# The long convolution of layer 1: sums and differences of steps n and 512 − n around its contractions

## The chip, the cores and the metric

The kernel runs on one core of one Trainium2 chip. The metric is the device time of one execution in microseconds (us). The core has a matrix engine (PE; the loads of its stationary operand are shown as PEld), a vector engine (DVE), a scalar engine (ACT), GpSimd (POOL) and a queue processor (SP) that issues most transfers. Everything here is float32, and every float32 matrix product shows as two passes in the trace, each with a weight load of its own.

## The reference, cut to what matters

The model has two layers over 512 steps of 1024 features. Layer 0 mixes the steps by attention and gating, layer 1 by a long convolution ("hyena"); each is followed by a residual and a mixture of experts that gathers rows of a big table. The part that matters here is the long convolution of layer 1:

```python
def long_conv(v, k2):
    L = v.shape[1]
    vf = jnp.fft.rfft(v.astype(F32), n=2 * L, axis=1)
    kf = jnp.fft.rfft(k2, n=2 * L, axis=0)
    y = jnp.fft.irfft(vf * kf[None], n=2 * L, axis=1)[:, :L]
    return y.astype(v.dtype)
...
    x0, x1, v = jnp.split(z, 3, axis=-1)
    k2 = hyena_filter(L, w1, b1, f1, w2, b2, f2, w3)
    v = v * x1
    y = (long_conv(v, k2) + v * d_skip) * x0
    return y @ w_out
```

With L = 512 this is a transform of length 1024 of 512 steps (the other 512 are zeros), a product of two complex spectra of 513 frequencies, and 512 steps of the transform back, each for 1024 features.

## The kernel before, in words

The transforms are plain matrix products with tables of cosines and sines. The spectrum of the filter is computed at the beginning of the program and lies in memory; `hyena_project` loads it back into `k_re` and `k_im`, beside the two input tables.

`hyena_project` computes 24 tiles of 128 features by 512 steps. For each tile PE makes 8 products (L1505), ACT copies the result with its bias (L1520), and DVE makes the three-tap convolution (L1532 to L1534); in the last 8 tiles DVE then multiplies `v` by its gate (L1538), so that `v_cols` holds the features on the partitions and the 512 steps in a row. The function is a block of its own: all engines meet at its end before `convolve` begins.

`convolve` has three stages.

- *Turning.* PE turns `v_cols` into `v_rows`, 128 steps on the partitions and 1024 features in a row, in 8 groups of four 128 by 128 blocks (L1583), and ACT copies each group out of PSUM (L1613). Four PSUM banks serve in turn.
- *Forward.* 8 units: 4 tiles of 128 frequencies by 2 halves of 512 features. A unit is 8 products of 512 columns (L1594), 4 for the real part and 4 for the imaginary part, each over 128 steps. Two pairs of PSUM banks serve in turn, so PE works one unit ahead of DVE, which multiplies the unit by the filter's spectrum with four products (L1626 to L1629) and joins them in place in `k_re` and `k_im` (L1633, L1634). The column 0 of the sines holds the signs of frequency 512, and for the first tile of frequencies a copy of one partition mends it (L1637). After the four products PE may fill the pair of banks again (`spectra_used`).
- *Inverse.* After all 8 units (`spectra_multiplied`), 8 tiles k of 128 features: 8 products of 512 columns each (L1605), over the 4 tiles of frequencies, real part with cosines and imaginary part with sines. DVE adds the skip term and multiplies by the gate `x0` (L1642, L1645) into `cols`.

At the end of `convolve` all engines meet again, and PE starts the next products (L1333, with `hy_w_out`), on which the experts of layer 1 follow. The order on each engine is that of the code; nothing schedules it anew. SP issues the first half of `hy_w_out`, the tables for the inverse stage, and, after the last unit of the forward stage, the other half of `hy_w_out`, whose place in the ring holds `v_rows` until then.

Of the kernel before, what the change touches and what calls it, by code (L numbers as in the profile page):

```python
# [25 lines left out]
P = 128  # L26
D = 1024
# [31 lines left out]
FFN = 64  # L59

# [1407 lines left out]
def hyena_project(nc, m, a):  # L1468
# [3 lines left out]
    with ExitStack() as scope:  # L1472
# [7 lines left out]
        def _(sp):  # L1480
# [4 lines left out]
            sp.dma_start(m.cos_in[:], a["cos_in"].rearrange("(t p) f -> p t f", p=P)).then_inc(m.dft_landed, 16)  # L1485
            sp.dma_start(m.sin_in[:], a["sin_in"].rearrange("(t p) f -> p t f", p=P)).then_inc(m.dft_landed, 16)
# [36 lines left out]
        def _(dve):  # L1523
# [4 lines left out]
            for i in range(tiles):  # L1528
# [14 lines left out]
def convolve(nc, m, a):  # L1543

    with ExitStack() as scope:  # L1550
# [5 lines left out]
        cos_out, sin_out = sb("cos_out_sb", [P, 4, SEQ]), sb("sin_out_sb", [P, 4, SEQ])  # L1556
# [6 lines left out]

        @block.sync
# [10 lines left out]
        def _(pe):  # L1575

            for i in range(2 * TT):
# [4 lines left out]
                for k in range(4):  # L1582
                    mm = pe.transpose(m.psum[:, 4 + i % 4, k * P:(k + 1) * P], m.v_cols[:, 4 * half + k, t * P:(t + 1) * P], m.ident[:])  # L1583
                mm.then_inc(m.v_turned, 1)
            pe.wait_ge(m.v_rows_taken, 2 * TT)
            pe.wait_ge(m.dft_landed, 64)
            for i in range(8):
                ft, cols = i // 2, slice((i % 2) * HALF, (i % 2 + 1) * HALF)
# [8 lines left out]
            pe.wait_ge(m.inverse_landed, 48)  # L1597
            pe.wait_ge(m.spectra_multiplied, 8)
            for k in range(KT):
                if k >= 4:  # L1600

                    pe.wait_ge(m.y_taken, k - 3)
# [7 lines left out]
        def _(act):  # L1610
            for i in range(2 * TT):
                act.wait_ge(m.v_turned, i + 1)
                act.copy(v_rows[:, i // 2, (i % 2) * HALF:(i % 2 + 1) * HALF], m.psum[:, 4 + i % 4, :]).then_inc(m.v_rows_taken, 1)  # L1613

        @block.vector
        def _(dve):
            m.vector.mark(dve.memset(minus[:], -1.0))
            m.vector.wait(dve)
            m.vector.link(dve, dve.memset(minus[0:1, 0:1], 0.0))
            dve.wait_ge(m.spectrum_loaded, 32)  # L1620
            for i in range(8):
                ft, cols = i // 2, slice((i % 2) * HALF, (i % 2 + 1) * HALF)
# [16 lines left out]
            dve.wait_ge(m.inverse_landed, 48)  # L1639
# [8 lines left out]
def program(nc, a):  # L1648
    with ExitStack() as whole:
# [89 lines left out]
        m.spectrum_ready = sem("spectrum_ready")  # L1739
        m.spectrum_taken = sem("spectrum_taken")  # L1740
# [149 lines left out]
```

## Time and profile before

| | us |
|---|---|
| median of 3 runs | 3618.03 |
| lowest, highest | 3616.53, 3621.87 |
| the profiled execution | 3622.08 |
| its span | 3619.9 |
| turning (first transpose to first forward pass) | 2082.32 to 2089.22 |
| forward (to the first inverse pass) | 2089.22 to 2148.60 |
| inverse (to the end of DVE's last instruction, 2206.35 + 0.69) | 2148.60 to 2207.04 |

Times inside the execution are counted from the start of its span. A pass that follows another starts before that one has drained, so the length of a run of passes is their spacing times their count and one drain. "PEclk" is the granted clock as a share of 2.4 GHz: 1.00 is 2.4 GHz, 0.50 is 1.2 GHz.

### The profile page before, as it was taken

Reading aid. Unit: us, or ns where it says so; the run is one execution under the profiler, and the core shown is the slowest. Engines: PE = TensorE matmul, PEld = TensorE weight load, DVE = VectorE, ACT = ScalarE, POOL = GpSimd, SP = SyncE. Lnnn points to the kernel's source line nnn. Section 1 sums busy time; section 2 is a strip of 40 time slices with the busy share of each in tenths; the row PEclk is TensorE's granted clock in tenths of the full one; section 3 lists DMA queues with packets and bytes.
Section 4 is the critical chain, followed back from the end, with each engine's and each line's share of the span. In section 5 each row is a group of like instructions: output and inputs, shape, how many; then the busy total and the mean of one; then the engine's idle time right before and its main releaser. Section 6 shows DMA issues by size and latency. Waiting matters only on the chain. (4 is left out here: it accounts for less than half of the span.)

```text
span 3619.9 us, 30188 instructions
## 1 busy us (share of the span) xinstructions
PE 3055.4 (84%) x7788; PEld 1320.0 (36%) x7788; DVE 2214.3 (61%) x4962; ACT 1036.7 (29%) x3107; POOL 1324.3 (37%) x1112
## 2 busy tenths in 40 slices
PE   8999898899987777787769999889998777777776
PEld 2344444344433322232224444334443232223222
DVE  4320667666666766776673334766666676667667
ACT  1011532333332333333321000333333333333332
POOL 0000323444444454545530000345444545555443
PEclk9999899999999999999999999999999999999999
DMA  9911228999999999999993111899999999999997
GB/s 354 382 64 70 68 71 329 422 421 421 413 421 419 393 422 422 422 409 422 422 390 140 47 70 70 351 421 420 421 407 421 419 399 422 422 422 414 422 422 328
DMA packets 173253, 1229.93 MB, mean 340 GB/s; under 512 B 20066, under 2 KB 20834, under 8 KB 32413
## 3 DMA queue, kind: packets, MB, share of 16 engines
q0 software_dynamic: 147456, 1073.81, 71.8%
q1 hardware_dynamic: 23360, 150.65, 10.8%
q10 hardware_dynamic: 2332, 4.22, 0.3%
q8 instruction: 48, 0.79, 0.1%
q14 instruction: 57, 0.46, 0.0%
HBM read 1222.28 MB, written 6.32 MB: 339 GB/s over the span
## 5 line engine op out<-in xcount | busy, mean ns | idle before, releaser
L1435 PE MATMUL psum<-weight_ring,ctx_cols 128*128 128x512 f32 x2048 | 957.1, 611 | 244.7 <-ACT ctx_cols L1311 244.7
L1178 DVE CUSTOM_DVE_ANT_0 weight_ring<-weight_ring,xm_rows 128x1024 f32<-128x1024 f32 x512 | 624.5, 1225 | 354.4 <-DMA weight_ring<-in_peer_uv,current 314.9
L1135 POOL DMA_INDIRECT weight_ring<-in_peer_uv,current x480 | 587.0, 1223 | 644.9 <-PE psum L1435 570.0
L1435 PEld LDWEIGHTS psum<-weight_ring,ctx_cols 128*128 128x128 f32 x2048 | 377.0, 193 | 788.7 <-ACT ctx_cols L1311 399.2
L1435 PE MATMUL psum<-mod_rows,ctx_cols 128*128 128x512 f32 x1024 | 510.6, 622 | 117.5 <-ACT ctx_cols L1311 117.5
L1303 ACT ACTIVATE dots<-dots 128x2 f32<-128x2 f32 x512 | 104.1, 203 | 1698.6 <-DVE dots L1178 1698.5
L1435 PE MATMUL psum<-rows_ring,ctx_cols 128*128 128x512 f32 x1024 | 501.0, 612 | 103.4 <-ACT ctx_cols L1311 103.4
L1178 DVE CUSTOM_DVE_ANT_0 rows_ring<-rows_ring,xm_rows 128x1024 f32<-128x1024 f32 x256 | 314.2, 1227 | 226.1 <-DMA rows_ring<-in_peer_uv,current 202.3
L1178 DVE CUSTOM_DVE_ANT_0 mod_rows<-mod_rows,xm_rows 128x1024 f32<-128x1024 f32 x256 | 313.8, 1226 | 215.5 <-DMA mod_rows<-in_peer_uv,current 199.3
L1135 POOL DMA_INDIRECT mod_rows<-in_peer_uv,current x240 | 297.5, 1240 | 325.8 <-PE psum L1435 287.4
L1135 POOL DMA_INDIRECT rows_ring<-in_peer_uv,current x240 | 288.7, 1203 | 289.1 <-PE psum L1435 255.4
L1311 ACT ACTIVATE ctx_cols<-ident_sb,weights 128x128 f32<-128x128 f32 x1024 | 354.9, 393 | 16.7
L1435 PEld LDWEIGHTS psum<-mod_rows,ctx_cols 128*128 128x128 f32 x1024 | 189.8, 194 | 400.7 <-ACT ctx_cols L1311 205.8
L1435 PEld LDWEIGHTS psum<-rows_ring,ctx_cols 128*128 128x128 f32 x1024 | 191.9, 195 | 384.7 <-issue 195.9
L1306 ACT ACTIVATE weights<-dots,gates_now 128x1 f32<-128x1 f32 x1024 | 245.7, 287 | 17.1 <-ACT dots L1303 0.3
L1135 POOL DMA_INDIRECT mod_rows<-in_peer_uv,idx x16 | 18.0, 1122 | 487.0 <-DVE idx L1064 463.9
L1373 PE MATMUL psum<-cols,wq 128*128 128x384 f32 x512 | 186.0, 486 | 0.0
L1505 PE MATMUL psum<-cols,weight_ring 128*128 128x512 f32 x384 | 165.1, 592 | 0.7 <-ACT cols L610 0.7
L740 POOL TENSOR_TENSOR xm_rows<-xm_rows,window 128x896 f32<-128x896 f32 x8 | 16.6, 2092 | 390.3 <-DMA xm_rows<-in_rpb_shifted 390.3
L1373 PEld LDWEIGHTS psum<-cols,wq 128*128 128x128 f32 x512 | 97.2, 190 | 95.2 <-issue 61.3
L1333 PE MATMUL psum<-weight_ring,cols 128*128 128x512 f32 x256 | 111.3, 593 | 3.3 <-PEq L1550 2.3
L664 DVE BATCH_NORM_STATS2 gv_stats<-gate_rows 128x6 f32<-128x512 f32 x4 | 2.5, 681 | 170.8 <-PEq L495 170.8
(220 smaller groups left out, 2821.5 us busy)
## 6 DMA issues: line engine op xcount, KB each, us to landing
wq<-in_peer_wq SPq DMA_DIRECT2D x32, 1024.0 KB, 9.2
weight_ring<-in_mod_w SPq DMA_DIRECT2D x12, 2048.0 KB, 11.9
front_ring<-in_mod_w SPq DMA_DIRECT2D x12, 2048.0 KB, 11.8
weight_ring<-in_hy_w_in SPq DMA_DIRECT2D x6, 2048.0 KB, 7.4
weight_ring<-in_ab_w_in SPq DMA_DIRECT2D x5, 2048.0 KB, 7.3
weight_ring<-in_peer_uv,current POOLq DMA_INDIRECT x480, 12.3
spectrum_saved<-ctx_cols ACTq DMA_DIRECT2D x16, 256.0 KB, 8.3
weight_ring<-in_ab_w_out SPq DMA_DIRECT2D x2, 2048.0 KB, 8.0
```

Of the source, the lines that this page charges most:

```text
L664: m.vector.mark(dve.bn_stats(stats[:, t, :], m.gate_rows[:, t, HALF:D]))
L740: pool.tensor_tensor(table[:, head % 4], table[:, head % 4], mask, ALU.add).then_inc(m.table_masked, 1)
L1135: pool.indirect_dma_start(out=ring[slot], out_offset=None, in_=table, in_offset=bass.IndirectOffsetOnAxis(ap=index, axis=0)).then_inc(m.ro ...
L1178: dve.tensor_tensor_reduce(out=u, in0=u, in1=m.xm[:, t, :], scale=1.0, scalar=0.0, op0=ALU.mult, op1=ALU.add, accum_out=dots[:, n % RING:n ...
L1303: act.activation(dots[:, at:at + 2], dots[:, at:at + 2], ACT.Gelu).then_inc(m.acted_ready, 1)
L1306: act.activation(weights[:, at + j:at + j + 1], dots[:, at + j:at + j + 1], ACT.Copy, scale=gates_now[:, 2 * pair + j:2 * pair + j + 1]).t ...
L1311: last = act.activation(diagonal[:, at + j, :], m.ident[:], ACT.Copy, scale=weights[:, at + j:at + j + 1])
L1333: mm = pe.matmul(m.psum[:, 2 * (t % 2) + half, :], m.cols[:, k, t * P:(t + 1) * P], w[half][:, k, :], start=k == 0, stop=k == KT - 1)
L1373: mm = pe.matmul(m.psum[:, 4 + hp % 2, 0:3 * P], m.wq[:, hp // 2 % 2, k, hp % 2 * P:(hp % 2 + 1) * P], m.cols[:, k, P:SEQ], start=k == 0, ...
L1435: mm = pe.matmul(m.psum[:, 2 * (t % 2) + half, :], diagonal[:, slot, :], v_part[slot][:, half * HALF:(half + 1) * HALF], start=False, stop ...
L1505: mm = pe.matmul(m.psum[:, i % 4, :], w[:, k, (i % 4) * P:(i % 4 + 1) * P], m.cols[:, k, 0:SEQ], start=k == 0, stop=k == KT - 1)
```

## The change

For the steps n and 512 − n the table of one frequency holds the same value, or the same with the other sign. After the change DVE forms, at the end of the projection, the sum and the difference of the steps n and 512 − n for n = 1 to 255 (`folded`; the steps 256 and 0 stand in column 0 of the two halves). Even frequencies then need the sums for their real part and the differences for their imaginary part, odd frequencies the other way round, each over 256 steps in place of 512. The tables' columns are put into the order 0, 4, 8, ..., then 2, 6, 10, ..., then the odd ones, so that a tile of 128 frequencies is even or odd as a whole; step 0 is added to or taken from step 256 in a row of its own (`even_first`). A forward unit has 4 products instead of 8, with 2 more for frequency 512 in the two units of tile 0, and the tiles come in the order 2, 3, 0, 1. In the inverse stage PE forms, for the steps 0 to 257 only, the part that is the same at n and 512 − n and the part that changes its sign (4 products of 258 columns, one of 258 columns over a single partition for frequency 512, and 4 of 256 columns), in two PSUM banks, and DVE adds and subtracts them into the 512 steps.

```diff
 def hyena_project(nc, m, a):
...
                     m.vector.link(dve, dve.tensor_tensor(v, v, conv[:], ALU.mult))
+                    low, high = v[:, 1:FOLD], v[:, SEQ - 1:FOLD:-1]
+                    even, odd = m.folded[:, i - 2 * KT, 0:FOLD], m.folded[:, i - 2 * KT, FOLD:SEQ]
+                    m.vector.mark(dve.tensor_tensor(even[:, 1:FOLD], low, high, ALU.add))
+                    m.vector.mark(dve.tensor_tensor(odd[:, 1:FOLD], low, high, ALU.subtract))
+                    m.vector.mark(dve.tensor_copy(even[:, 0:1], v[:, FOLD:FOLD + 1]))
+                    m.vector.mark(dve.tensor_copy(odd[:, 0:1], v[:, 0:1]))
+                    m.vector.wait(dve)
...
 def convolve(nc, m, a):
+    units = [(ft, half) for ft in (2, 3, 0, 1) for half in range(2)]
...
-            sp.dma_start(cos_out[:], a["cos_out"].rearrange("(f p) t -> p f t", p=P)).then_inc(m.inverse_landed, 16)
-            sp.dma_start(sin_out[:], a["sin_out"].rearrange("(f p) t -> p f t", p=P)).then_inc(m.inverse_landed, 16)
+            sp.dma_start(sum_out[:], a["sum_out"].rearrange("(f p) t -> p f t", p=P)).then_inc(m.inverse_landed, 16)
+            sp.dma_start(difference_out[:], a["difference_out"].rearrange("(f p) t -> p f t", p=P)).then_inc(m.inverse_landed, 16)
+            sp.dma_start(top_out[:], a["top_out"]).then_inc(m.inverse_landed, 16)
...
-                for table, bank in ((m.cos_in, 2 * (i % 2)), (m.sin_in, 2 * (i % 2) + 1)):
-                    for t in range(TT):
-                        mm = pe.matmul(m.psum[:, bank, :], table[:, t, ft * P:(ft + 1) * P], v_rows[:, t, cols],
-                                       start=t == 0, stop=t == TT - 1)
+                if i == 4:
+
+                    pe.wait_ge(m.rows_completed, 2)
+                for t in range(2):
+                    rows = even_rows(ft, t) if ft < 2 else v_rows[:, 2 + t, :]
+                    pe.matmul(re, m.cos_fold[:, t, columns], rows[:, cols], start=t == 0, stop=t == 1)
+                for t in range(2):
+                    rows = v_rows[:, 2 + t, :] if ft < 2 else even_rows(ft, t)
+                    mm = pe.matmul(im, m.sin_fold[:, t, columns], rows[:, cols], start=t == 0, stop=t == 1 and ft > 0)
+                if ft == 0:
+
+                    for t in range(2):
+                        mm = pe.matmul(im, m.top_fold[:, t, :], even_rows(0, t)[:, cols], start=False, stop=t == 1)
                 mm.then_inc(m.v_spectrum_ready, 1)
...
-                for n, (part, table) in enumerate(((m.k_re, cos_out), (m.k_im, sin_out))):
-                    for ft in range(4):
-                        mm = pe.matmul(m.psum[:, 4 + k % 4, :], part[:, ft, k * P:(k + 1) * P], table[:, ft, :],
-                                       start=n == ft == 0, stop=n == 1 and ft == 3)
+                if k >= 2:
+
+                    pe.wait_ge(m.y_taken, k - 1)
+                total, difference = m.psum[:, 4 + 2 * (k % 2), 0:FOLD_OUT], m.psum[:, 5 + 2 * (k % 2), 0:FOLD]
...
+                for ft in range(4):
+                    part = m.k_re if ft < 2 else m.k_im
+                    pe.matmul(total, part[:, ft, features], sum_out[:, ft, :], start=ft == 0, stop=False)
+                pe.matmul(total, m.k_im[0:1, 0, features], top_out[:], start=False, stop=True)
+                for ft in range(4):
+                    part = m.k_im if ft < 2 else m.k_re
+                    mm = pe.matmul(difference, part[:, ft, features], difference_out[:, ft, :], start=ft == 0, stop=ft == 3)
                 mm.then_inc(m.y_ready, 1)
...
         @block.scalar
...
+                if i < 2:
+
+                    for first in range(2):
+                        act.copy(even_first[:, first, cols], m.psum[:, 4 + i % 4, :]).then_inc(m.first_rows_taken, 1)
+                act.copy(v_rows[:, i // 2, cols], m.psum[:, 4 + i % 4, :]).then_inc(m.v_rows_taken, 1)
...
+            dve.wait_ge(m.first_rows_taken, 4)
+            dve.wait_ge(m.v_rows_taken, 6)
+            dve.tensor_tensor(even_first[0:1, 0, :], v_rows[0:1, 2, :], v_rows[0:1, 0, :], ALU.add).then_inc(m.rows_completed, 1)
+            dve.tensor_tensor(even_first[0:1, 1, :], v_rows[0:1, 2, :], v_rows[0:1, 0, :], ALU.subtract).then_inc(m.rows_completed, 1)
...
-                dve.scalar_tensor_tensor(mixed[:], m.v_cols[:, k, :], skip[:, k:k + 1], m.psum[:, 4 + k % 4, :],
-                                         ALU.mult, ALU.add).then_inc(m.y_taken, 1)
-                dve.wait_ge(m.y_taken, k + 1)
+                total, difference = m.psum[:, 4 + 2 * (k % 2), 0:FOLD_OUT], m.psum[:, 5 + 2 * (k % 2), 0:FOLD]
+                m.vector.link(dve, dve.tensor_copy(total_sb, total))
+                m.vector.mark(dve.tensor_tensor(mixed[:, 0:FOLD], total_sb[:, 0:FOLD], difference, ALU.add))
+                m.vector.mark(dve.tensor_copy(mixed[:, FOLD:FOLD + 1], total_sb[:, FOLD:FOLD + 1]))
+                m.vector.mark(dve.tensor_tensor(mixed[:, SEQ - 1:FOLD:-1], total_sb[:, 1:FOLD], difference[:, 1:FOLD], ALU.subtract))
+                m.vector.wait(dve)
+                dve.engine_nop().then_inc(m.y_taken, 1)
+                m.vector.link(dve, dve.scalar_tensor_tensor(mixed[:], m.v_cols[:, k, :], skip[:, k:k + 1], mixed[:], ALU.mult, ALU.add))
                 m.vector.link(dve, dve.tensor_tensor(m.cols[:, k, 0:SEQ], mixed[:], m.x0[:, k, :], ALU.mult))
```

PE before, the first units of the forward stage (`weight_ring` is the place of `v_rows`, the tables are the stationary operand, and one row is one product, or as many as its count says):

```order
L1594 MATMUL psum<-weight_ring,cos_in_sb 128x512 [waits dft_landed,v_rows_taken]
L1594 MATMUL psum<-weight_ring,cos_in_sb 128x512 x3
L1594 MATMUL psum<-weight_ring,sin_in_sb 128x512 x4
L1594 MATMUL psum<-weight_ring,cos_in_sb 128x512 x4
L1594 MATMUL psum<-weight_ring,sin_in_sb 128x512 x4
L1594 MATMUL psum<-weight_ring,cos_in_sb 128x512 [waits spectra_used]
```

PE after, the fourth and the fifth unit of the same stage:

```order
L1612 MATMUL psum<-weight_ring,cos_fold_sb 128x512 [waits spectra_used]
L1612 MATMUL psum<-weight_ring,cos_fold_sb 128x512
L1615 MATMUL psum<-weight_ring,sin_fold_sb 128x512 x2
L1612 MATMUL psum<-even_first,cos_fold_sb 128x512 [waits rows_completed,spectra_used]
L1612 MATMUL psum<-weight_ring,cos_fold_sb 128x512
L1615 MATMUL psum<-weight_ring,sin_fold_sb 128x512 x2
L1619 MATMUL psum<-even_first,top_fold_sb 128x512
L1619 MATMUL psum<-weight_ring,top_fold_sb 128x512
```

A unit has 4 products where it had 8, and those of tile 0 have 6; the waits for DVE stand between the same units as before.

DVE before, from the last unit of the forward stage into the inverse stage (`mod_rows` is the place of the four partial products, `xm_rows` that of the gate `x0`; "ISA" is the empty instruction that signals PE):

```order
L1633 SCALAR_TENSOR_TENSOR k_re<-mod_rows,minus 128x512 [waits spectra_used,vector_steps]
L1634 TENSOR_TENSOR k_im<-mod_rows 128x512
L1638 ISA [waits vector_steps]
L1642 SCALAR_TENSOR_TENSOR skip_mixed<-v_cols,skip,psum 128x512 [waits y_ready,inverse_landed]
L1645 TENSOR_TENSOR cols<-skip_mixed,xm_rows 128x512 [waits y_taken]
```

DVE after, at the same place:

```order
L1671 SCALAR_TENSOR_TENSOR k_re<-mod_rows,minus 128x512 [waits spectra_used,vector_steps]
L1672 TENSOR_TENSOR k_im<-mod_rows 128x512
L1676 ISA [waits vector_steps]
L1682 COPY even_first<-psum 128x258 [waits y_ready,inverse_landed]
L1683 TENSOR_TENSOR skip_mixed<-even_first,psum 128x256 [waits vector_steps]
L1684 COPY skip_mixed<-even_first 128x1
L1685 TENSOR_TENSOR skip_mixed<-even_first,psum 128x255
L1687 ISA [waits vector_steps]
L1688 SCALAR_TENSOR_TENSOR skip_mixed<-v_cols,skip,skip_mixed 128x512
L1689 TENSOR_TENSOR cols<-skip_mixed,xm_rows 128x512 [waits vector_steps]
```

A tile of the inverse stage has 6 instructions of DVE and a signal where it had two instructions; the forward unit is unchanged on DVE.

## Rows read from the trace of the kernel before

**Rows 1.** The page: the span, and part 1, busy time of each engine.
```profile
span 3619.9 us, 30188 instructions
...
PE 3055.4 (84%) x7788; PEld 1320.0 (36%) x7788; DVE 2214.3 (61%) x4962; ACT 1036.7 (29%) x3107; POOL 1324.3 (37%) x1112
```

**Rows 2.** Windows: three stretches of the convolution (first line: the columns).
```profile
core 0: us, PE busy (x) PEld busy (x) DVE busy (x) ACT busy (x) POOL busy (x), PEclk, DMA share, GB/s
2082.30:2089.20 6.90, 6.12 (x32) 5.90 (x32) 0.12 (x2) 4.49 (x8) 0.00 (x0) 0.64 0.86 311
2089.20:2148.60 59.40, 55.20 (x129) 24.27 (x129) 31.52 (x50) 0.00 (x0) 0.00 (x0) 1.00 0.15 52
2148.60:2207.00 58.40, 56.87 (x128) 24.78 (x128) 11.45 (x16) 0.00 (x0) 0.00 (x0) 0.97 0.04 18
```

**Rows 3.** Timeline of PE: start, length, line, operation, count, idle time before it.
```profile
2082.32 6.12 PE L1583 MATMUL psum<-ident_sb,v_cols 128*128 128x128 f32 x32 [4.28 <-PEq L1472]
2089.22 3.70 PE L1594 MATMUL psum<-weight_ring,cos_in_sb 128*128 128x512 f32 x8 [0.78 <-ACT weight_ring L1613]
...
2148.60 5.37 PE L1605 MATMUL psum<-cos_out_sb,k_re 128*128 128x512 f32 x8 [4.18 <-DVEq L1638]
...
2153.80 3.60 PE L1605 MATMUL psum<-sin_out_sb,k_im 128*128 128x512 f32 x8
...
2207.81 27.70 PE L1333 MATMUL psum<-weight_ring,cols 128*128 128x512 f32 x64 [2.35 <-PEq L1550]
```

**Rows 4.** Timeline of DVE, same columns, from the projection's end to the convolution's end.
```profile
2081.03 0.69 DVE L1538 TENSOR_TENSOR v_cols<-v_cols,conv 128x512 f32<-128x512 f32 x1
...
2096.49 0.69 DVE L1626 TENSOR_TENSOR mod_rows<-psum,k_re 128x512 f32<-128x512 f32 x1 [13.97 <-PE psum L1594]
...
2098.30 0.68 DVE L1629 TENSOR_TENSOR mod_rows<-psum,k_re 128x512 f32<-128x512 f32 x1
...
2099.75 0.68 DVE L1634 TENSOR_TENSOR k_im<-mod_rows 128x512 f32<-128x512 f32 x1
2100.47 0.41 DVE L1637 COPY k_im<-mod_rows 1x512 f32<-1x512 f32 x1
...
2147.71 0.68 DVE L1634 TENSOR_TENSOR k_im<-mod_rows 128x512 f32<-128x512 f32 x1
...
2205.57 0.75 DVE L1642 SCALAR_TENSOR_TENSOR skip_mixed<-v_cols,skip,psum 128x512 f32<-128x512 f32 x1 [5.40 <-PE psum L1605]
2206.35 0.69 DVE L1645 TENSOR_TENSOR cols<-skip_mixed,xm_rows 128x512 f32<-128x512 f32 x1
```

**Rows 5.** Timeline of ACT: the copies of turned blocks.
```profile
2083.44 0.59 ACT L1613 COPY weight_ring<-psum 128x512 f32<-128x512 f32 x1 [4.68 <-PE psum L1583]
...
2087.60 1.56 ACT L1613 COPY weight_ring<-psum 128x512 f32<-128x512 f32 x3 [0.16 <-PE psum L1583]
```

**Rows 6.** Timeline of PE in layer 0: one run of 256-column passes.
```profile
249.29 3.62 PE L540 MATMUL psum<-ctx_cols,weight_ring 128*128 128x256 f32 x16
```

**Rows 7.** Groups of weight loads, kept apart by shape: those of rows 6.
```profile
L540 PEld LDWEIGHTS psum<-ctx_cols,weight_ring 128*128 128x128 f32 x64 | 12.2, 190 | 3.4 <-issue 1.9
```

**Rows 8.** Groups of DVE by shape: narrow instructions, and a copy from PSUM.
```profile
L361 DVE COPY mod_parts<-psum 128x512 f32<-128x512 f32 x24 | 16.6, 691 | 39.6 <-PE psum L276 39.5
...
L1049 DVE TENSOR_TENSOR expd<-best 128x32 f32<-128x32 f32 x34 | 6.4, 190 | 0.2
...
L928 DVE TENSOR_SCALAR moments_peer<-moments_peer 128x1 f32<-128x1 f32 x16 | 2.5, 154 | 0.6
```

**Rows 9.** Windows: the granted clock (PEclk) in three other stretches, columns as above.
```profile
1600.00:1800.00 200.00, 149.85 (x321) 58.16 (x320) 136.08 (x315) 69.46 (x218) 104.24 (x86) 0.99 1.01 422
2149.00:2150.00 1.00, 1.00 (x2) 0.33 (x1) 0.00 (x0) 0.00 (x0) 0.00 (x0) 0.50 0.99 426
2206.00:2207.00 1.00, 0.00 (x0) 0.00 (x0) 0.97 (x2) 0.00 (x0) 0.00 (x0) 1.00 0.03 8
```

**Rows 10.** DMA issues: the last table that the inverse contraction needs.
```profile
sin_out_sb<-in_sin_out SPq DMA_DIRECT2D x1, 1024.0 KB, 12.7
```

More of the change, by code:

```diff
@@ L59 @@
 FFN = 64
+FOLD = SEQ // 2
+FOLD_OUT = FOLD + 2
 MAGIC = 1.5 * 2 ** 23
@@ L1562, in convolve, with even_rows @@
         block = scope.enter_context(nc.Block(no_gpsimd_drain=True))
+        def even_rows(ft, t):
+            return even_first[:, ft, :] if t == 0 and ft < 2 else v_rows[:, t, :]
         @block.sync
@@ L1582, in _ @@
                 for k in range(4):
-                    mm = pe.transpose(m.psum[:, 4 + i % 4, k * P:(k + 1) * P], m.v_cols[:, 4 * half + k, t * P:(t + 1) * P], m.ident[:])
+                    mm = pe.transpose(m.psum[:, 4 + i % 4, k * P:(k + 1) * P], m.folded[:, 4 * half + k, t * P:(t + 1) * P], m.ident[:])
                 mm.then_inc(m.v_turned, 1)
             pe.wait_ge(m.v_rows_taken, 2 * TT)
-            pe.wait_ge(m.dft_landed, 64)
-            for i in range(8):
-                ft, cols = i // 2, slice((i % 2) * HALF, (i % 2 + 1) * HALF)
+            pe.wait_ge(m.fold_landed, 48)
@@ L1589, in _ @@
+            for i, (ft, half) in enumerate(units):
+                columns, cols = slice(ft * P, (ft + 1) * P), slice(half * HALF, (half + 1) * HALF)
+                re, im = m.psum[:, 2 * (i % 2), :], m.psum[:, 2 * (i % 2) + 1, :]
                 if i >= 2:
                     pe.wait_ge(m.spectra_used, i - 1)
-                for table, bank in ((m.cos_in, 2 * (i % 2)), (m.sin_in, 2 * (i % 2) + 1)):
-                    for t in range(TT):
-                        mm = pe.matmul(m.psum[:, bank, :], table[:, t, ft * P:(ft + 1) * P], v_rows[:, t, cols],
-                                       start=t == 0, stop=t == TT - 1)
+                if i == 4:
[9 more added lines that the diff above has]
+                        mm = pe.matmul(im, m.top_fold[:, t, :], even_rows(0, t)[:, cols], start=False, stop=t == 1)
@@ L1612, in _ @@
                 act.wait_ge(m.v_turned, i + 1)
-                act.copy(v_rows[:, i // 2, (i % 2) * HALF:(i % 2 + 1) * HALF], m.psum[:, 4 + i % 4, :]).then_inc(m.v_rows_taken, 1)
+                cols = slice((i % 2) * HALF, (i % 2 + 1) * HALF)
+                if i < 2:
+                    for first in range(2):
+                        act.copy(even_first[:, first, cols], m.psum[:, 4 + i % 4, :]).then_inc(m.first_rows_taken, 1)
+                act.copy(v_rows[:, i // 2, cols], m.psum[:, 4 + i % 4, :]).then_inc(m.v_rows_taken, 1)
         @block.vector
@@ L1619, in _ @@
             m.vector.link(dve, dve.memset(minus[0:1, 0:1], 0.0))
+            dve.wait_ge(m.first_rows_taken, 4)
+            dve.wait_ge(m.v_rows_taken, 6)
+            dve.tensor_tensor(even_first[0:1, 0, :], v_rows[0:1, 2, :], v_rows[0:1, 0, :], ALU.add).then_inc(m.rows_completed, 1)
+            dve.tensor_tensor(even_first[0:1, 1, :], v_rows[0:1, 2, :], v_rows[0:1, 0, :], ALU.subtract).then_inc(m.rows_completed, 1)
             dve.wait_ge(m.spectrum_loaded, 32)
-            for i in range(8):
-                ft, cols = i // 2, slice((i % 2) * HALF, (i % 2 + 1) * HALF)
+            for i, (ft, half) in enumerate(units):
+                cols = slice(half * HALF, (half + 1) * HALF)
                 dve.wait_ge(m.v_spectrum_ready, i + 1)
@@ L1739, in program @@
         m.spectrum_ready = sem("spectrum_ready")
+        m.fold_landed = sem("fold_landed")
+        m.first_rows_taken = sem("first_rows_taken")
+        m.rows_completed = sem("rows_completed")
         m.spectrum_taken = sem("spectrum_taken")
@@ L1829, in constants @@
     cos_in, sin_in = np.cos(turn), np.sin(turn)
-    weight = np.where(n == 0, 1.0, 2.0)[:, None] / NFFT
-    cos_out, sin_out = weight * cos_in, weight * sin_in
     sin_in[:, 0] = alternating
-    sin_out[0, :] = alternating / NFFT
+    order = np.concatenate([n[0::4], n[2::4], n[1::2]])
+    cos_in, sin_in = cos_in[:, order], sin_in[:, order]
+    low = n[:FOLD]
+    turn_fold = 2 * np.pi * (np.outer(low, order) % NFFT) / NFFT
+    cos_fold, sin_fold = np.cos(turn_fold), np.sin(turn_fold)
+    sin_fold[0, :] = np.where(order % 2 == 1, np.where(order % 4 == 1, 1.0, -1.0), 0.0)
+    top_fold = np.zeros((FOLD, P))
+    top_fold[:, 0] = 1.0 - 2.0 * (low % 2)
+    weight = np.where(order == 0, 1.0, 2.0)[:, None] / NFFT
+    out = np.arange(FOLD_OUT)
+    turn_out = 2 * np.pi * (np.outer(order, out) % NFFT) / NFFT
+    even = (order % 2 == 0)[:, None]
+    sum_out = weight * np.where(even, np.cos(turn_out), np.sin(turn_out))
+    difference_out = (weight * np.where(even, np.sin(turn_out), np.cos(turn_out)))[:, :FOLD]
+    top_out = (1.0 - 2.0 * (out % 2))[None, :] / NFFT
     picks = np.zeros((P, 2, P), dtype=f)
```

24 lines of the change are left out of this document (15 added, 9 removed).

## The prediction

> **What bounds the kernel now.** I read the page first: PE is busy for 84% of a span of 3619.9 us [rows 1]. That is an average over stages, so I cut out the convolution with windows. In the forward stage PE is busy for 55.20 of 59.40 us, in the inverse stage for 56.87 of 58.40 [rows 2], while DVE has 31.52 and 11.45. Then the timelines, for the hand-overs. Three waits are visible on PE: 4.28 us before the turning (the projection's end and the meeting of the engines), 4.18 us before the inverse stage (DVE finishes the last unit), and 2.35 us before the next products [rows 3]. No work of another stage lies beside the convolution: the next products begin 0.77 us after DVE's last instruction, which ends at 2206.35 + 0.69 = 2207.04 [rows 3, 4], and the experts follow on them. So each microsecond taken from this chain should come off the end, and the question is what PE's time falls to, and whether DVE, with more to do, takes its place.
>
> **Prices.** 64 passes of 512 columns take 27.70 us and 8 take 3.60 [rows 3]: (27.70 − 3.60)/56 = 0.430 us a pass, with 0.16 us of drain at the end of a run. 16 passes of 256 columns take 3.62 us [rows 6]: (3.62 − 0.16)/16 = 0.216 us. A product is two passes. 258 columns are not in the trace; by length they are 0.216 × 258/256 = 0.218. For a two-input DVE instruction 512 columns take 0.69 us [rows 4] and 32 take 0.19 [rows 8], so 256 are estimated at 0.19 + 224 × 0.00104 = 0.42, and 0.34 when the next one does not depend on it (the four products of a unit start 0.60 apart, 0.08 less than they last [rows 4]). A copy from PSUM costs what a two-input instruction does (0.69 for 512 columns [rows 8]), so 258 columns cost 0.43. An instruction of one column costs up to 0.15 [rows 8], taken as 0.07 where it overlaps its neighbours. No row has an operand with a step of −1. Below, it could cost nothing beyond 0.42; above, I allow double, the price of 512 columns, 0.69. I take 0.42, the row of the same kind.
>
> **Projection's end.** In the last 8 tiles DVE gets two 255-column instructions and two of one column. For the first 7 tiles DVE waits longer than that for ACT anyway. The last tile's share is bare, since all engines meet behind it: 0.03 + 0.34 + 0.34 + 0.15 = **+0.9 us** (0.8 to 1.5).
>
> **Turning.** ACT copies the first two groups three times, 12 copies instead of 8. The copies followed PE until the clock rose; back to back three take 1.56, so 0.49 apart [rows 5]. The first starts 1.12 us after the first transpose [rows 3, 5]; six copies end the first two groups at 4.6 us, while PE, which may refill a bank only after its third copy, waits little. The last copy ends about 7.1 us after the first transpose, and the forward stage starts at 7.2 instead of 2089.22 − 2082.32 = 6.9 [rows 3]: **+0.3 us** (0 to 0.9; the upper end if PE is still at 1.2 GHz for the last two groups, whose clock now is 0.64 in the mean [rows 2]). The two one-partition instructions that mend step 0 start when six copies are done, and are over before the first unit's result; they cost nothing.
>
> **Forward.** A unit on PE is 8 passes, 3.44 us, and 12 passes, 5.16 us, for the two units of tile 0. DVE's part is unchanged: from 2096.49 to 2099.75 + 0.68 it is 3.94 us, with the mending copy 4.39 [rows 4]; with signal and wait I take 4.05 and 4.50. **DVE becomes the bound.** The first unit reaches it 3.44 + 0.39 = 3.83 us after the first pass (now 7.27 for 16 passes: 16 × 0.430 + 0.39 [rows 3, 4]). Then: four units at 4.05, start of the fifth at 20.0; the two units of tile 0 make PE the later once (the sixth starts at 25.2 instead of 24.5); the seventh at 29.7, the eighth at 33.8, end at 37.7. PE follows 0.21 us behind (2148.60 against 2148.39 [rows 3, 4]): 37.9 us in place of 2148.60 − 2089.22 = 59.4. **−21.5 us.** If unit and signal cost 0.2 more each, it is −20; if PE's next unit hides them all, −22.
>
> **Inverse.** PE has ended its last unit at 31.7 and waits 6.2 us for DVE. After a wait of 4.18 us it now starts at 1.2 GHz (clock 0.50 [rows 9]), and its first 8 passes take 5.37 us against 3.60 later [rows 3]; I take the same 1.8 us again, and up to 2.5 for a longer stretch at that level. Per tile: 10 passes of 258 columns and 8 of 256, 2.18 + 1.73 = 3.91 us; 8 tiles 31.3 us, where 128 passes of 0.430 stood. DVE per tile: copy 0.46, sum 0.34, column 0.07, difference 0.45, signal 0.05, then 0.78 and 0.69: 2.84 us, under PE's 3.91, so hidden but for the last. 31.3 + 1.8 + 0.2 + 2.84 = 36.1 us instead of 2207.04 − 2148.60 = 58.4. **−22.3 us.** The tables land long before: the last one took 12.7 us [rows 10] and has some 45.
>
> **Next stage.** DVE's end is 1.37 us longer (2.84 against 0.75 + 0.03 + 0.69 = 1.47), so PE waits 3.7 us instead of 2.35 before L1333. After 2.35 the clock had stayed at 1.00 [rows 9]; after 4.18 and 4.28 it had fallen [rows 2, 9]. 3.7 is nearer to these, so I charge one more start at 1.2 GHz: **+1.8 us** (0 to 1.8).
>
> **Sum.** 0.9 + 0.3 − 21.5 − 22.3 + 1.8 = −40.8 us. The profiled execution took 3622.1 (span 3619.9 and 2.2 around it), 4.1 above the median of 3618.0; 3622.1 − 40.8 = 3581.3, and by the median **3577 us**.
>
> **A rule against it.** 16 passes of 256 columns follow each other at 0.216 us, though each has a weight load of 0.190 us [rows 6, 7]: the loads are hidden even at half the columns. The Trainium skill (TensorE: Matmul & The Clock Gate, Part 3, The mechanism) says that a weight load overlaps a running product only where the two use different row groups, which full 128-row products do not. The trace does not agree with it; by it the changed kernel would be the third rival below.
>
> **Rivals.**
> 1. *Smaller gain, same sign:* signals and dependent waits on DVE cost more than 0.1 a unit, and a second stretch at 1.2 GHz comes in the turning or the first unit. For it: rows 2 show the turning at 0.64. Against: rows 4 show waits of some 0.03 between DVE instructions. About 8 us less gain, 3585.
> 2. *The reversed operand:* if a step of −1 costs some 2 us instead of 0.42, DVE's tile is 4.4 us, above PE's 3.91, and the inverse stage runs at DVE's pace: 8 × 4.4 in place of 8 × 3.91 and three bare instructions, +9: 3586. It decides from 1.5 us an instruction. Nothing in the trace speaks for it or against.
> 3. *Bare weight loads:* at half the columns each inverse pass costs 0.190 + 0.217: 144 × 0.407 = 58.6 instead of 31.3, 27 us more: 3604. Rows 6 and 7 speak against it.
> 4. *Slower than before, by the clock:* DVE's bound leaves gaps in PE's forward stage, and PE stays at 1.2 GHz through both stages. Passes cost 0.86 and 0.43: forward 72 × 0.86 + 0.4 + 3.9 + 0.2 = 66.4 (+7 against now), inverse 144 × 0.434 + 0.2 + 2.8 = 65.5 (+7); with +0.9, +0.3 and 1.8 that is 17 us slower, 3635. It outweighs the gain once PE spends about 70% of the two stages at 1.2 GHz (40.8 of the 28.5 + 29.4 us that the low level would add). Against it: between 1600 and 1800 us PE is busy for only 149.85 of 200 us and the clock is 0.99 [rows 9], while the gaps I expect in the forward stage are some 0.6 us in 4.
>
> **How the numbers follow.** Forecast 0.79 (3571 to 3583); rival 1 0.09; rival 2 0.04; rival 3 0.03; rival 4 0.03; 0.02 that a wait further on (a gather of the experts) swallows the gain, split between no change and slower. The bounds of the terms add to about −46 to −33, which is 3572 to 3585; the runs shown spread by some 3 us to either side, so the range is 3569 to 3588, with rivals 1 and 2 taken in. A measurement of this kernel tells about 0.2%, 7 us, from no change. Faster 0.95, same 0.01, slower 0.04.
>
> **What will show it.** In the changed profile: PE passes 0.43 apart in each forward unit, with gaps between units ended by DVE, DVE without idle time there save once, and about 38 us for the stage; 256- and 258-column passes at 0.216 to 0.218, clock 0.50 only at the start of the inverse stage, and about 36 us for it; DVE's tile under 3 us with idle time before each copy from PSUM; the 255-column instructions near 0.42; 12 copies on ACT with the forward stage about 7.2 us after the first transpose; and the first products at L1333 some 41 us earlier against the span's start, starting at 0.50. I am wrong if the reversed instructions cost over 1 us, if passes of half the columns do not halve, if the clock falls inside a stage, or if the stretch behind L1333 is longer than before by more than the 1.8 us charged.

## The result, and the profile after

The changed kernel takes 3582.47 us in the median (3580.62 to 3588.39, 4 runs), against 3617.61 us of the kernel before (3616.53 to 3621.87, 4 runs). The ratio is 0.9903, 95% interval 0.9891 to 0.9914: 35 us faster, between 31 and 39. The forecast was 3577 us, with a range of 3569 to 3588.

The page of the profiled execution (the span, and part 1; of before in [rows 1]):

```profile
span 3580.9 us, 30190 instructions
...
PE 3014.5 (84%) x7748; PEld 1312.2 (37%) x7748; DVE 2233.9 (62%) x5028; ACT 1038.2 (29%) x3111; POOL 1313.4 (37%) x1112
```

PE's timeline of the convolution (start, length, line, operation, count, idle time before it), to be laid beside [rows 3]:

```profile
2083.68 5.85 PE L1597 MATMUL psum<-ident_sb,folded 128*128 128x128 f32 x32 [5.19 <-PEq L1475]
...
2090.83 1.98 PE L1612 MATMUL psum<-weight_ring,cos_fold_sb 128*128 128x512 f32 x4 [1.30 <-ACT weight_ring L1647]
...
2128.66 2.06 PE L1631 MATMUL psum<-sum_out_sb,k_re 128*128 128x258 f32 x4 [6.09 <-DVEq L1676]
...
2134.73 1.04 PE L1631 MATMUL psum<-sum_out_sb,k_re 128*128 128x258 f32 x4
2135.60 1.03 PE L1631 MATMUL psum<-sum_out_sb,k_im 128*128 128x258 f32 x4
2136.56 0.70 PE L1632 MATMUL psum<-top_out_sb,k_im 1*128 1x258 f32 x2
2137.19 1.13 PE L1635 MATMUL psum<-difference_out_sb,k_im 128*128 128x256 f32 x4
2138.16 1.03 PE L1635 MATMUL psum<-difference_out_sb,k_re 128*128 128x256 f32 x4
2139.02 1.03 PE L1631 MATMUL psum<-sum_out_sb,k_re 128*128 128x258 f32 x4
...
2168.58 29.40 PE L1336 MATMUL psum<-weight_ring,cols 128*128 128x512 f32 x64 [3.63 <-PEq L1557]
```

The five lines from 2134.73 on are one tile of the inverse stage. Its first four passes of 258 columns begin 0.87 us before the next group: 0.217 each, as by length. The next four take 0.96, the two of the product over one partition (`1*128 1x258`) 0.63 where two such passes make 0.44, the four behind it 0.97 instead of 0.86, and the last four 0.86 again. The tile is 4.29 us long, not 3.91.

DVE's timeline, same columns, beside [rows 4]: the end of the projection, the first products of forward units (L1664), and the inverse stage.

```profile
2081.47 0.69 DVE L1542 TENSOR_TENSOR v_cols<-v_cols,conv 128x512 f32<-128x512 f32 x1
2082.20 0.42 DVE L1545 TENSOR_TENSOR folded<-v_cols 128x255 f32<-128x255 f32 x1
...
2094.64 0.69 DVE L1664 TENSOR_TENSOR mod_rows<-psum,k_re 128x512 f32<-128x512 f32 x1 [2.36 <-PE psum L1615]
...
2098.62 0.69 DVE L1664 TENSOR_TENSOR mod_rows<-psum,k_re 128x512 f32<-128x512 f32 x1
...
2110.59 0.69 DVE L1664 TENSOR_TENSOR mod_rows<-psum,k_re 128x512 f32<-128x512 f32 x1
...
2115.74 0.69 DVE L1664 TENSOR_TENSOR mod_rows<-psum,k_re 128x512 f32<-128x512 f32 x1 [0.76 <-PE psum L1619]
...
2134.99 0.43 DVE L1682 COPY even_first<-psum 128x258 f32<-128x258 f32 x1 [6.54 <-PE psum L1635]
2135.46 0.42 DVE L1683 TENSOR_TENSOR skip_mixed<-even_first,psum 128x256 f32<-128x256 f32 x1
2135.80 0.15 DVE L1684 COPY skip_mixed<-even_first 128x1 f32<-128x1 f32 x1
2135.86 0.41 DVE L1685 TENSOR_TENSOR skip_mixed<-even_first,psum 128x255 f32<-128x255 f32 x1
...
2139.29 0.43 DVE L1682 COPY even_first<-psum 128x258 f32<-128x258 f32 x1 [1.51 <-PE psum L1635]
...
2165.06 0.43 DVE L1682 COPY even_first<-psum 128x258 f32<-128x258 f32 x1 [1.51 <-PE psum L1635]
...
2167.16 0.69 DVE L1689 TENSOR_TENSOR cols<-skip_mixed,xm_rows 128x512 f32<-128x512 f32 x1
```

The 255-column sum takes 0.42 us; the one with a reversed result (L1685) 0.41. In the forward stage a unit's first product follows the one before by 3.98 us without a wait: DVE is the bound. Between units DVE waits for PE only at 2115.74, the place where PE's longer unit of tile 0 is the later. In the inverse stage the copies from PSUM are 4.29 us apart, and 1.5 us of it DVE waits for PE.

| stage, us | forecast | before | after |
|---|---|---|---|
| turning | 7.2 | 6.90 | 7.15 |
| forward, to the first inverse pass | 37.9 | 59.38 | 37.83 |
| inverse, to DVE's end | 36.1 | 58.44 | 39.19 |
| 64 passes of the next product | 29.5 | 27.70 | 29.40 |
| first transpose to the end of these | | 153.19 | 114.30 |

### The profile page after: what moved, and what is told of

Its sections match the earlier page's. It is cut to its first block and busy times, and to the rows that moved or that the text cites. A ratio compares the mean times of both kernels' runs of the same rounds, so it can differ in the third digit from the quotient of the medians.

```text
span 3580.9 us, 30190 instructions
## 1 busy us (share of the span) xinstructions
PE 3014.5 (84%) x7748; PEld 1312.2 (37%) x7748; DVE 2233.9 (62%) x5028; ACT 1038.2 (29%) x3111; POOL 1313.4 (37%) x1112
## 5 line engine op out<-in xcount | busy, mean ns | idle before, releaser
L1336 PE MATMUL psum<-weight_ring,cols 128*128 128x512 f32 x256 | 113.0, 600 | 4.6 <-PEq L1557 3.6
```

The costliest lines, as they stand in the source:

```text
L1336: mm = pe.matmul(m.psum[:, 2 * (t % 2) + half, :], m.cols[:, k, t * P:(t + 1) * P], w[half][:, k, :], start=k == 0, stop=k == KT - 1)
```

## The experiments

The theory after the result: the three stages are bound as forecast, and the inverse stage is 3.1 us longer because the product over one partition leaves weight loads bare; the clock costs what its waits cost; the rest of the difference between 41 and 35 us lies outside the convolution. The experiments take these apart. The tables' numbers below are read from the timelines as above.

**Sizes of the small product, one per pair of tiles.**

```diff
-        top_out = sb("top_out_sb", [1, FOLD_OUT])
+        top_out = sb("top_out_sb", [P, FOLD_OUT])
...
-                pe.matmul(total, m.k_im[0:1, 0, features], top_out[:], start=False, stop=True)
+                top_rows = (1, 32, 64, P)[k // 2]
+                pe.matmul(total, m.k_im[0:top_rows, 0, features], top_out[0:top_rows, :], start=False, stop=True)
```

> The product for frequency 512 in the inverse stage runs over 1 partition in tiles 0 and 1, over 32 in tiles 2 and 3, over 64 in tiles 4 and 5 and over all 128 in tiles 6 and 7; the further rows of its table are zeros, so the sums stay the same. In the changed kernel a tile takes 4.29 us where 18 passes of 0.216 to 0.218 make 3.91. Theory A (a product over fewer than 128 partitions lets the weight loads next to it stand bare): tiles 6 and 7 take 3.91 us, tiles 0 to 5 about 4.29. Rival B (the cost lies in the 258 columns, in the third accumulation into one bank or in the change of banks): all tiles stay at 4.29. Rival C (the cost grows with how few partitions there are): 4.29 falling step by step to 3.91 between 1, 32, 64 and 128.

DVE's copies from PSUM, one per tile, of this kernel (the third tile to the last):

```profile
2143.58 0.43 DVE L1683 COPY even_first<-psum 128x258 f32<-128x258 f32 x1 [1.50 <-PE psum L1636]
...
2147.88 0.43 DVE L1683 COPY even_first<-psum 128x258 f32<-128x258 f32 x1 [1.51 <-PE psum L1636]
...
2152.18 0.43 DVE L1683 COPY even_first<-psum 128x258 f32<-128x258 f32 x1 [1.51 <-PE psum L1636]
...
2156.47 0.43 DVE L1683 COPY even_first<-psum 128x258 f32<-128x258 f32 x1 [1.51 <-PE psum L1636]
...
2160.38 0.43 DVE L1683 COPY even_first<-psum 128x258 f32<-128x258 f32 x1 [1.11 <-PE psum L1636]
...
2164.28 0.43 DVE L1683 COPY even_first<-psum 128x258 f32<-128x258 f32 x1 [1.11 <-PE psum L1636]
```

The copies stand one tile apart: 4.30 and 4.30 us (a tile over 32, one over 64 partitions), 4.29 (64), then 3.91 and 3.90 (128). Over 1 partition it is 4.29 to 4.30 in the changed kernel. Theory A holds, and neither the width nor the banks nor a graded cost is left: fewer than 128 partitions cost 0.39 us, the same for 1, 32 and 64. The one execution took 3582.53 us; its inverse stage began with a long stretch at 1.2 GHz and lasted 40.90 us.

**The small product over 128 partitions in all tiles.**

```diff
-        top_out = sb("top_out_sb", [1, FOLD_OUT])
+        top_out = sb("top_out_sb", [P, FOLD_OUT])
...
-                pe.matmul(total, m.k_im[0:1, 0, features], top_out[:], start=False, stop=True)
+                pe.matmul(total, m.k_im[:, 0, features], top_out[:], start=False, stop=True)
```

> The product for frequency 512 runs over all 128 partitions in every tile. Theory A: the inverse stage is 8 x 0.39 = 3.1 us shorter than in the changed kernel, 36.1 us from its first pass to the end of DVE's last instruction instead of 39.2, as the prediction had it, and the median falls by about 3 us to some 3579. Rival B: 39.2 us and no change.

The weight loads (PEld) of one tile, first of the changed kernel, then of this one:

```profile
2135.38 0.84 PEld L1631 LDWEIGHTS psum<-sum_out_sb,k_im 128*128 128x128 f32 x4
2136.56 0.29 PEld L1632 LDWEIGHTS psum<-top_out_sb,k_im 1*128 1x128 f32 x2 [0.34 <-issue]
2137.19 0.73 PEld L1635 LDWEIGHTS psum<-difference_out_sb,k_im 128*128 128x128 f32 x4 [0.34 <-issue]
```

```profile
2141.57 0.84 PEld L1631 LDWEIGHTS psum<-sum_out_sb,k_im 128*128 128x128 f32 x4
2142.44 0.41 PEld L1632 LDWEIGHTS psum<-top_out_sb,k_im 128*128 128x128 f32 x2
2142.87 0.84 PEld L1635 LDWEIGHTS psum<-difference_out_sb,k_im 128*128 128x128 f32 x4
```

In the changed kernel the load of the one-partition product, and the load behind it, each begin 0.34 us after the load before has ended, and 0.07 us before the end that PE's timeline gives for the product in front (2135.60 + 1.03 and 2136.56 + 0.70): it looks as if they wait for it, though the trace names no cause. Over 128 partitions no such gap is left. All tiles are 3.90 to 3.91 apart. The stage is 37.16 us, not 36.1, because it began with a longer stretch at 1.2 GHz than the changed kernel's; the two runs below in which the clock stayed at 1.00, with 37.50 us over 1 partition and 34.38 over 128, give the 3.1 us without it. The next product took 30.34 us here, also by a longer stretch at 1.2 GHz. The median is 3582.04 us, ratio 0.9900 (0.9876 to 0.9923): 3579 was not reached, and 3 us can't be told from these figures.

**Unread products in PE's waits.**

```diff
                 mm.then_inc(m.z_ready, 1)
+            for _ in range(5):
+                pe.matmul(m.psum[:, 7, :], m.ident[:], m.cols[:, 0, 0:SEQ], start=True, stop=True)
...
+            for _ in range(6):
+                pe.matmul(m.psum[:, 7, :], m.ident[:], m.v_cols[:, 0, :], start=True, stop=True)
             pe.wait_ge(m.inverse_landed, 64)
...
                 mm.then_inc(m.y_ready, 1)
+            for _ in range(3):
+                pe.matmul(m.psum[:, 0, :], m.ident[:], m.v_cols[:, 0, :], start=True, stop=True)
```

> PE makes products that nobody reads while it waits: 5 of 512 columns at the end of the projection, 6 before the inverse stage, 3 at the end of it (0.86 us each, so they end before the waits of 5.2, 6.1 and 3.6 us do). Theory (the clock falls in these waits and costs 1.7 to 1.8 us at the start of the inverse stage and again at L1336): the granted clock stays at 1.00 through all three, the first inverse passes come 0.218 apart, the 64 passes of L1336 take 27.7 us instead of 29.4, the turning is bound by ACT and about 0.5 us shorter; together 3.5 to 4.5 us less than the changed kernel. Rival (the clock is not set by these waits, or the products delay what follows): no gain, or up to 2 us lost.

The clock stayed at 1.00; turning 6.69, forward 37.82, inverse 37.50, next product 27.70: 110.44 us in all, 3.9 less than 114.30. Median 3573.63, ratio 0.9875 (0.9853 to 0.9898). The median is 8.8 us below the changed kernel's, not 3.9, but across two series; the intervals overlap, and the trace shows no further term.

**The kernel before, a second profile.**

> The kernel before once more, for a second profile. Its profiled execution lay 4.5 us above its median, while that of the changed kernel lies 0.5 above its own, so the two traces differ by 39.0 us where the medians differ by 35.1. If the variation lies in the gathers of the experts, this trace shows the same times up to layer 0's experts and in the convolution (59.4 and 58.4 us) within 0.2 us, and another length of the two stretches of the experts, by some us. If the convolution itself varies, one of its stages differs by more than 1 us.

Forward again 59.38, inverse 58.17, next product 27.70, but the turning 6.18 instead of 6.90 us: the convolution itself varied by 1.0 us (152.17 against 153.19), by the clock at the starts of its stages. The turning begins at 2085.08 instead of 2082.32, and from L1333's first pass to the end of the span it is 1409.6 us instead of 1412.1. So the first half of the expectation missed: by PE's timelines this execution is 4.1 us late already at 95 us, before any expert. The experts of layer 1 did differ, by 2.5 us. Over all the profiles of this study the first transpose stands between 2080.1 and 2089.6 us, and the last stretch lasts 1409.0 to 1414.1. So a single profile carries some 10 us that are not the change's, and the convolution is best read by its stages.

**The forward stage alone.** The inverse stage and its tables are those of the kernel before (the diff is that of the change, the other way round).

> Only the forward stage works on sums and differences; the inverse stage is that of the kernel before (128 passes of 512 columns), with its sine table loaded into the place of the folded steps after the turning. Theory (the gains of the two halves add, each found in its own stage): forward 37.8 us from its first pass to the first inverse pass as in the changed kernel, inverse 58.4 to 59.4 us as before, PE's wait before L1336 2.3 us with the clock kept at 2.4 GHz and its 64 passes at 27.7 us; 20 to 21 us less than before, some 3597. Rival (the two halves overlap, so that one alone gives nearly all or nearly nothing): 3582 or 3617.

Forward 37.82, inverse 59.49, next product 29.35, 134.56 us in all: 18.6 less than before, and 17.7 with the 0.9 at the projection's end, where 20 to 21 was expected. The forward stage is as expected, but 1.2 GHz cost more: the inverse stage lost some 2.8 us by it instead of 1.8, and L1336 1.65 us after a wait of only 2.3 us, which explains most of what is lacking. Median 3600.52, ratio 0.9956 (0.9940 to 0.9972), which is 20.4 us below the kernel before on the same chip (3620.87); the interval of that, 10 to 22 us, holds 17.7 as well.

**The inverse stage alone.** Projection, turning and forward stage of the kernel before.

> Only the inverse stage works on sums and differences; projection, turning and forward stage are those of the kernel before. Theory: forward 59.4 us as before, inverse 39.2 us, L1336 begins with a stretch at 1.2 GHz (29.4 us for its 64 passes); 58.4 - 39.2 - 1.7 = 17.5 us less than before, some 3600. Rival (the halves overlap): 3582 or 3617.

Forward 59.38, inverse 38.97, next product 29.40, 134.67 us: 18.5 less than before (0.7 of it from a turning of 6.18). Median 3604.96, ratio 0.9949 (0.9931 to 0.9968), 15.9 us below the kernel before on that chip. By the stages the two halves, 17.7 and 18.5, make 36.2; together they gave 153.19 − 114.30 − 0.9 = 38.0. They add, within what the clock does at the starts.

**Joining on POOL.** DVE only makes the four products of units 0 to 3 and 6.

```diff
-        parts = m.mod[:, 0:2 * D].rearrange("p (s n) -> p s n", s=4)
+        on_pool = (0, 1, 2, 3, 6)
+        both_parts = m.mod[:, 0:2 * D].rearrange("p (s n) -> p s n", s=4), m.folded[:, 0:4, :]
...
+                pool.tensor_tensor(m.k_re[:, ft, cols], parts[:, 0, :], parts[:, 1, :], ALU.subtract).then_inc(m.pool_joined, 1)
+                pool.tensor_tensor(m.k_im[:, ft, cols], parts[:, 2, :], parts[:, 3, :], ALU.add).then_inc(m.pool_joined, 1)
...
+                if i in on_pool:
+                    dve.engine_nop().then_inc(m.parts_made, 1)
+                    continue
```

> For 5 of the 8 forward units POOL joins the four partial products (two instructions, 128 x 512), DVE only makes them; two buffers of partial products instead of one. Theory (DVE's 3.98 us a unit bounds the forward stage): PE becomes the bound, 72 passes of 0.43 us and then DVE's last unit: 31.0 + 0.4 + 3.9 + 0.2 = 35.5 us instead of 37.8, so 2.3 us less than the changed kernel and hardly a gap on PE. Rival (the stage is bound by PE's products and its hand-over, not by DVE): 37.8 us as before. A second rival: POOL's instructions slow DVE's down beside them, which shows as products longer than 0.69 us, and the stage is as long or longer.

DVE's first products of four units, and two of POOL's instructions, in this kernel:

```profile
2100.51 0.69 DVE L1678 TENSOR_TENSOR mod_rows<-psum,k_re 128x512 f32<-128x512 f32 x1 [2.35 <-PE psum L1616]
...
2103.87 0.69 DVE L1678 TENSOR_TENSOR folded<-psum,k_re 128x512 f32<-128x512 f32 x1 [0.88 <-PE psum L1616]
...
2107.30 0.69 DVE L1678 TENSOR_TENSOR mod_rows<-psum,k_re 128x512 f32<-128x512 f32 x1 [0.95 <-PE psum L1616]
...
2110.74 0.69 DVE L1678 TENSOR_TENSOR folded<-psum,k_re 128x512 f32<-128x512 f32 x1 [0.95 <-PE psum L1616]
```

```profile
2106.56 1.27 POOL L1657 TENSOR_TENSOR k_re<-folded 128x512 f32<-128x512 f32 x1 [0.86 <-DVEq L1685]
2107.78 1.27 POOL L1658 TENSOR_TENSOR k_im<-folded 128x512 f32<-128x512 f32 x1
```

Now the units follow PE, 3.36 to 3.44 us apart, and DVE waits. The stage is 35.63 us, 2.2 less: DVE was the bound. DVE's products last 0.68 to 0.69 beside POOL's, as without. The inverse stage, behind a wait of 4.46 us, again began at 1.2 GHz and took 39.67 us. Median 3578.32, ratio 0.9878 (0.9857 to 0.9898).

**All three.** Small product over 128 partitions, unread products (5, 4, 3), joining on POOL.

> The changed kernel with the product for frequency 512 over 128 partitions, unread products in PE's three waits (5, 4 and 3 of them) and the joining on POOL. If the causes are independent, the terms add: 3.1 (bare weight loads) + 3.9 (clock) + 2.3 (DVE) = 9.3 us less than the changed kernel from the first transpose to the end of L1336's first 64 passes, and about 3573. If the clock and the shorter wait before the inverse stage are the same term, about 8.

Turning 6.69, forward 35.63, inverse 34.38, next product 27.70, 105.14 us in all: 9.2 less than the changed kernel, against 9.3 expected. The terms add. Median 3572.13, ratio 0.9863 (0.9846 to 0.9879).

**Another order of the units.**

```diff
-    units = [(ft, half) for ft in (2, 3, 0, 1) for half in range(2)]
+    units = [(ft, half) for half in range(2) for ft in (2, 3, 0, 1)]
...
-                if i == 4:
+                if i == 2:
 
                     pe.wait_ge(m.rows_completed, 2)
...
-            pe.wait_ge(m.spectra_multiplied, 8)
+            pe.wait_ge(m.spectra_multiplied, 4)
             for k in range(KT):
+                if k == 4:
+                    pe.wait_ge(m.spectra_multiplied, 8)
```

> The changed kernel with its 8 forward units in another order: the four of the first 512 features, then the four of the others. The inverse stage needs the first half alone for its tiles 0 to 3, so PE waits for four units before tile 0 and for eight before tile 4. Theory (the 6.1 us that PE waits for DVE's last units, and the stretch at 1.2 GHz behind them, are bare only because the inverse stage waits for all units): PE goes on without a wait, the clock stays at 2.4 GHz, and from the first forward pass to DVE's last instruction it is 31.7 + 8 x 4.29 + 0.2 + 2.8 = 69.0 us instead of 77.0, 8 us less. Rival (DVE, bound in the forward stage, is then late for the first inverse tiles, and PE waits at the third tile for its bank): 72 to 75 us.

The waits of PE in this kernel, from the projection's end to L1336 (line waiting, what it waited for: us in total, times, longest):

```profile
PE psum L1597 <- PEq L1475: 5.2, 1, 5.2
PE psum L1336 <- PEq L1557: 3.6, 1, 3.6
PE psum L1612 <- ACT weight_ring L1649: 0.7, 1, 0.7
PE psum L1612 <- DVE mod_rows L1669: 0.3, 1, 0.3
```

No wait and no slow start stand before the inverse stage. From the first forward pass to DVE's end it is 69.37 us where the changed kernel has 77.02. The turning took 7.36, and the next product, behind its wait, 29.40. Median 3571.89, ratio 0.9870 (0.9855 to 0.9886).

**This order with the other two mends, and the changed kernel again.**

> The same order, the product for frequency 512 over 128 partitions, and unread products in the waits at the projection's end and before L1336. If the terms add: 8 (order) + 3.1 (bare weight loads) + 0.5 (turning) + up to 1.7 (L1336 without a stretch at 1.2 GHz) = 13 us less than the changed kernel; its median some 3569.

Turning 6.69, then 66.26 us to DVE's end, next product 27.70: 101.38 us, 12.9 less than the changed kernel's first profile. Median 3569.78, ratio 0.9853 (0.9830 to 0.9875). It is the lowest median here, 12.9 us below the changed kernel's on the same chip, but its interval overlaps those of the order alone, of all three and of the unread products.

> The changed kernel once more, on the same chip as the two above and with a second profile. The convolution as before within 0.2 us but for the stretches at 1.2 GHz: turning 7.1 us, forward 37.8, inverse 39.2, L1336 27.7 or 29.4. The ratio to the kernel before again about 0.990.

Turning 7.15, forward 37.84, next product 29.40, but inverse 41.94 instead of 39.19. Median 3582.66 (5 runs), ratio 0.9895 (0.9878 to 0.9912). Windows over the beginning of the inverse stage, of the changed kernel's first profile (first line: the columns) and of this one:

```profile
core 0: us, PE busy (x) PEld busy (x) DVE busy (x) ACT busy (x) POOL busy (x), PEclk, DMA share, GB/s
2128.66:2131.66 3.00, 3.00 (x7) 2.44 (x8) 0.00 (x0) 0.00 (x0) 0.00 (x0) 0.50 0.13 55
2131.66:2134.66 3.00, 3.00 (x12) 1.92 (x12) 0.00 (x0) 0.00 (x0) 0.00 (x0) 0.93 0.00 0
```

```profile
2125.78:2131.78 6.00, 6.00 (x13) 3.95 (x14) 0.00 (x0) 0.00 (x0) 0.00 (x0) 0.50 0.10 44
2131.78:2134.78 3.00, 3.00 (x9) 2.37 (x8) 0.25 (x1) 0.00 (x0) 0.00 (x0) 0.50 0.00 0
2134.78:2167.00 32.22, 30.04 (x126) 22.40 (x124) 20.48 (x47) 0.00 (x0) 0.00 (x0) 1.00 0.00 1
```

The same code after the same wait of 6.09 us stays at 1.2 GHz for some 3.4 us in one execution (3.00, and a seventh of the next window) and for 9 in the other, which costs 2.75 us more.

## Why the prediction was right or wrong

*Bounds and prices.* Right, but for the small product below. Passes of 256 columns came 0.216 apart and of 258 columns 0.217; the 255-column instructions took 0.41 to 0.42 with a step of −1 as without, so rival 2 falls; rival 3 (all weight loads bare) falls too, and so does rival 4: within a stage the clock never fell. The measured time is nearer to rival 1's 3585 than to 3577, but not by its causes: DVE's unit took less than was charged, and the turning only 0.25 us more.

*Projection's end and turning.* Forecast +0.9 and +0.3, measured +0.92 (0.60 us from DVE's last gate product to the first transpose before, 1.52 after) and +0.25. By the clock the turning was between 6.69 and 7.36 in the profiles of folded steps.

*Forward.* Forecast 37.9, measured 37.83, by the mechanism named: DVE's 3.98 a unit (I took 4.05) and one wait at the units of tile 0. One idle gap of 0.47 us stands inside DVE's seventh unit, which the sum did not have; it is about what the shorter units had gained, so that the total is closer than its parts. The gap is at the same instruction in the five other profiles with this order of units and DVE's joining, and in neither with the other order; its cause stays open.

*Inverse.* Forecast 36.1, measured 39.19. **The step that failed is "10 passes of 258 columns and 8 of 256, 3.91 us a tile":** it priced the product over one partition like any other. The runs with 1, 32, 64 and 128 partitions show 0.39 us a tile for the small one, 8 × 0.39 = 3.1, which is the whole miss. With the small product over 128 partitions the 18 passes do cost 3.91. The trace of before held the sign of it. In PE's timeline there, at the end of an expert tile, four full passes are followed by products over one partition:

```profile
1887.33 1.88 PE L1435 MATMUL psum<-mod_rows,ctx_cols 128*128 128x512 f32 x4
1889.14 1.98 PE L1453 MATMUL psum<-zeros 1*128 1x512 f32 x4
```

Four passes of 0.43 from 1887.33 on would have let the next begin at 1889.05; it begins 0.09 later. I had passed over this row. The Trainium skill (TensorE: Matmul & The Clock Gate, Part 3, The mechanism) says that a weight load overlaps a running product only where their row groups differ; earlier in the section it also lets a load for the background weight buffer go ahead. By row groups alone the trace does not agree: loads of the same 128 rows were hidden behind passes of 0.216 us, and those at a change between 128 rows and fewer stood bare.

*The start at 1.2 GHz.* The 1.8 us taken from before was right for this profile (inverse 39.19, against 37.50 with unread products in the wait: 1.7), and its range, up to 2.5, too small: the windows show 3.4 to 9 us at 0.50 behind the same wait, and the stage took up to 41.94 us, 4.4 more than 37.50.

*Next stage.* The +1.8 was measured as 29.40 − 27.70 = 1.70, but the reason I gave, that 3.7 us of waiting is nearer to those after which the clock had fallen, holds only in part. PE's first lines at L1336, of the run with the forward stage alone and of that with the joining on POOL:

```profile
2186.27 29.35 PE L1336 MATMUL psum<-weight_ring,cols 128*128 128x512 f32 x64 [2.31 <-PEq L1557]
```

```profile
2172.74 27.70 PE L1336 MATMUL psum<-weight_ring,cols 128*128 128x512 f32 x64 [3.63 <-PEq L1557]
```

After 2.31 us of waiting the clock had fallen and the 64 passes took 29.35; after 3.63 it had not and they took 27.70. Of the seven profiles with a wait of 3.63 us here, six show 29.40 or, once, 30.34 us, so up to 2.6 us lost where 1.8 was the bound; of the three with 2.31 to 2.35 us, two show 27.70. Whether it falls in a wait of this length is not set by the length alone.

*The sum.* −40.8 forecast. By the stages it came to 114.30 − 153.19 + 0.9 = −38.0: 3.1 us less gain in the inverse stage, and 0.3 more from all the rest. Between the medians it is −35.1, with an interval from 31 to 39 us that holds 38.0, so the runs do not show that anything else was lost. The profiled executions differ by 39.1: outside the stretch from the first transpose on, the changed one is 0.4 us later before the projection's end and 1.5 us shorter behind the next product, and executions of one kernel differ there by more. I had taken one profile's distance to its median, 4.1 us, as a constant of the kernel; it is the luck of one execution.

## What to carry to other kernels

When a change halves the columns or the contraction of a stage, price the engine behind it first: here the products' work was halved, and DVE's unchanged 3.98 us a unit took over, which another order (start what needs half the result when half is there) or a second engine gave back. Fill a product over few partitions up with zeros to all 128, where it stands among full ones. And read a gain by its stage when whole executions differ by 10 us for other reasons.

## What the runs showed of the hardware that was not expected

A product over 1, 32 or 64 partitions among products over 128 cost 0.39 us more, whichever of the three, and its own weight load and the one behind it were not hidden: each had 0.33 to 0.34 us of idle time before it; over 128 partitions it cost its 0.43 and no more. After waits of 6.1 us for DVE, PE stayed at 1.2 GHz for 3.4, 5.5, 5.7, 8.7 and 9.2 us of unbroken passes in five profiles (the windows' PEclk, summed over half microseconds), though the kernels differ there only in one small product or in the inverse stage and its tables. POOL joined two 128 x 512 operands in 1.27 us beside DVE and in 1.26 while DVE waited. The Trainium skill (SBUF — State Buffer, SBUF: two separate sides) states that a DVE instruction with two SBUF inputs and a POOL instruction that reads SBUF share a port pair, which whichever starts first holds for its whole length. DVE's products here have one input in PSUM, and the trace agrees as far as it goes: they took 0.68 to 0.69 us with POOL busy and without. No DVE instruction with two SBUF inputs ran beside POOL's joins, so the lock itself is not shown here.
